# Second block: order of cuts at the openings, the merge and the index rounds, and the third branch's squares on ScalarE

## The chip, the cores and the metric

The kernel runs on one core of a Trainium2 chip. The metric is the device time of one execution in microseconds, the median of several.

## The reference, cut to what matters

The program computes two blocks, each of two layers, over 256 tokens of width 1024 in float32. The first block and its experts are not touched by the change. In the second block a layer l is:

```python
x = x + 0.5 * swiglu_2(rmsnorm(x, norm_g[l, 0]), ffn_w_gate[l, 0], ffn_w_up[l, 0], ffn_w_down[l, 0])
x = x + hybrid_mixer_2(rmsnorm(x, norm_g[l, 1]), ...)
x = x + 0.5 * swiglu_2(rmsnorm(x, norm_g[l, 2]), ffn_w_gate[l, 1], ffn_w_up[l, 1], ffn_w_down[l, 1])

# hybrid_mixer_2
proj = h @ w_in            # 3272 columns of branches a, b, c, then 3 x 1024 gate columns
qa, ka = rope(rmsnorm(qa)), rope(rmsnorm(ka));  qi, ki = rope(qi), rope(ki)      # index heads
qb, kb = rope(rmsnorm(qb)), rope(rmsnorm(kb))
qc, kc = rope(rmsnorm(qc)), rope(rmsnorm(kc))   # third branch: 8 + 8 heads of 64, each normed by itself
lam = exp(sum(lp[0] * lp[1])) - exp(sum(lp[2] * lp[3])) + lam_init
o_a, o_b, o_c = dsa_attention(...), moba_attention(...), diff_attention(..., lam, ...)
merged = sigmoid(ga) * (o_a @ w_a) + sigmoid(gb) * (o_b @ w_b) + sigmoid(gc) * (o_c @ w_c)
return merged @ w_out
```

## The kernel before, in words

**Split products.** Every large product is made of three float32r products. A weight is cut into a high part (a cast by ScalarE, `hi_cut`, L1977) and a low part (raw minus high, by VectorE, `lo_cut`, L1190), and `three` (L557 to L559) multiplies high by high, low by high and high by low. The columns (the transposed activations, xT) are cut in the same way, by `hi_tile` (ScalarE) and `lo_tile` (VectorE).

**Steps.** The work is a list of steps of 512 weight columns by 1024 rows (`PHASES`): a half feed-forward ("half", 11 steps with gate and up columns), "in2" (7 steps, the last of 200 columns), "gate2" (6 steps), "merge2" (2), "out2" (2), and the second half feed-forward. A step's weights come in two halves of 1 MB, called first and second half here. The raw buffer (`rawg`) holds one step. SyncE loads a half of the next step as soon as `lo_cut` has read that half of this step (`load_step`, semaphore s_lo). The cut buffers hold two steps, so `hi_cut` of step s also waits until step s-2 is multiplied. TensorE does a step as two pieces (token tile 0, then tile 1) of 24 matmuls each; a piece also waits until VectorE or ScalarE has read the results of the piece two before it (`await_read`).

**Order.** Each engine's instructions stand in one queue, in the order in which the Python functions emit them. VectorE's is written in `vector_engine_after` (half, opening, in2, index, mix2, merge2, opening, out2, half), ScalarE's in `scalar_engine_after`, TensorE's in `tensor_engine_after`. POOL makes the roots (a power of -0.5).

**Openings.** `scalar_open` and `vector_open` stand where a new norm begins. They cut the transposed columns of tile 1 and the weights of the phase's second step. For "half" and "in2" (which are not in `BY_TILE`) the order is: first half of the weights, columns of tile 1, second half of the weights; ScalarE's sums of squares (`square`) stand after the first half and at the end. For "in", "out" and "out2" both halves stand ahead of the columns.

**in2.** `vector_linear` emits for each step i: `lo_cut` of the next step, the reads of the two pieces into Z (`read_scaled_to`, L1204), then the next part of the generator `vector_prepare_2`. That generator norms and turns (rope) branch a and the index heads, branch b, and at last branch c: `head_squares(C2Q, 16)` (two multiplications and two reductions of 128x1024, L1338 and L1339) after step 5, a root on POOL, then `head_scale` and the turn after step 6. The cut of the first gate2 step stands between them, ahead of the reads of step 6.

**Index rounds.** In nine rounds (`tensor_index`, `scalar_index`, `vector_index`) TensorE transposes one index head, scores the one before it, and does one half piece (12 matmuls) of gate2. ScalarE cuts the gate weights (`scalar_gates`), copies the transposed head and applies Relu. VectorE adds the scores (L1549) and cuts the low parts (`lo_gates`). After them come 21 rounds of attention heads ("mix2").

**merge2.** The last of four groups of attended columns (`turn_attended`, `hi_attended`, `lo_attended` with j = 3) is transposed amid the first piece of merge2. Before it come the other three groups. In the old order VectorE cuts both halves of the second merge2 step ahead of that last group; ScalarE casts them behind its own part of the group. Then ScalarE applies Sigmoid to the gates (L2135).

Of the kernel before, what the change touches and what calls it, by code (L numbers as in the profile page):

```python
# [10 lines left out]
SEQ, D = 256, 1024  # L11
NT = SEQ // P
KT = D // P
CH = 512
# [25 lines left out]
ROT2 = 16  # L40
# [128 lines left out]
def program(nc, A, C, out):  # L169
    ctx = ExitStack()  # L170
    with ctx:
# [135 lines left out]
        s_own, s_open = sem("own_norm_scaled"), sem("gates_opened")  # L307
        s_lam, s_lame = sem("lambda_sums"), sem("lambda_exps")
        s_added = sem("residual_added")
        s_moe_rt, s_moe_sc, s_moe_e, s_moe_x = sem("router_cut"), sem("router_scored"), sem("choice_gap"), sem("choice_exp")  # L310
        s_moe_hh, s_moe_ch, s_moe_rk, s_moe_go = sem("tokens_hi_cut"), sem("choices_ready"), sem("ranks_summed"), sem("routed")
        s_again = sem("ranks_lowered")
# [918 lines left out]
                V.wait_ge(s_open, 2 * dict((STEP["merge2", l], l) for l in range(DEPTH))[s] + t + 1)  # L1231
            read_merge(s, i, t)

        def vector_linear(name, read=None, beside=(), next_cut=True, first_cut=True):
            pieces = iter(beside)
            n = dict(PHASES)[name]
            for i in range(n):
                s = STEP[name] + i
                if (next_cut or i < n - 1) and (first_cut or i > 0):
                    lo_cut(s + 1)  # L1240
                if read is not None:
                    for t in range(NT):
                        V.wait_ge(s_mm, POS[s][t] + 1)
                        read(s, i, t)
                next(pieces, None)
            for _ in pieces:
                pass
# [40 lines left out]
        def vector_open(name):  # L1288

            s = STEP[TAKES[name]] + 1  # L1290
            lo_cut(s, (0,))
            if TAKES[name][0] in BY_TILE:
                lo_cut(s, (1,))
            lo_tile(name, 1, gain_of(name))
            if TAKES[name][0] not in BY_TILE:
                lo_cut(s, (1,))

        def lo_columns(name, r, x=None):
            n = 4 * TURN[name] + r
# [39 lines left out]
                settle(V.tensor_reduce(ss[:, t * heads:(t + 1) * heads], sq.rearrange("p (h d) -> p h d", d=HD), AX.X, ALU.add))  # L1339
            V.tensor_scalar(ss[:, 0:n], ss[:, 0:n], 1.0 / HD, 1e-6, ALU.mult, ALU.add).then_inc(s_sums, 1)  # L1340

        def head_scale(c0, heads, gains, n):
            need_root(n)
            for t in range(NT):
                x = Z[:, t, c0:c0 + heads * HD].rearrange("p (h d) -> p h d", d=HD)
                settle(V.tensor_tensor(x, x, rs[:, t * heads:(t + 1) * heads].unsqueeze(2).to_broadcast([P, heads, HD]), ALU.mult))
                for h0, nh, row in gains:
                    y = x[:, h0:h0 + nh, :]
                    settle(V.tensor_tensor(y, y, row.unsqueeze(1).to_broadcast([P, nh, HD]), ALU.mult))
# [81 lines left out]
        def vector_prepare_2(l):  # L1431

            def gain(j):
                return pb[:, j * HD:(j + 1) * HD]

            def arrived(i):
                await_read(V, STEP["in2", l] + i, 1)

            def turn_by_angles(c0, nh):
                for t in range(NT):  # L1440
                    rotate(heads3(Z[:, t, :], c0, nh), nh, ROT2 // 2, rope2[:, t, :, :], [rawd[:, j, CH:] for j in range(2)])
            n = ROOT["prep2", l]
            yield
            V.wait_ge(s_rowp, 32 * DEPTH + 32 * (l + 1))
            arrived(1)
            head_squares(A2Q, 5)
            yield
            head_scale(A2Q, 5, [(0, 4, gain(0)), (4, 1, gain(1))], n)
            for c0, nh in ((A2Q, 5), (IQ, 9)):
                turn_by_angles(c0, nh)  # L1450
            for t in range(NT):
                i = V.tensor_scalar(Z[:, t, IW:IW + IDX_HEADS], Z[:, t, IW:IW + IDX_HEADS], (IDX_HEADS * HD) ** -0.5, None, ALU.mult)
            settle(i)
            V.engine_nop().then_inc(s_ready, 1)
            yield
            arrived(3)
            head_squares(B2Q, 8)
            yield
            head_scale(B2Q, 8, [(0, 4, gain(2)), (4, 4, gain(3))], n + 1)
            turn_by_angles(B2Q, 8)  # L1460
            V.engine_nop().then_inc(s_ready, 1)
            yield
            arrived(5)
            head_squares(C2Q, 16)
            for j in range(2):
                i = V.tensor_tensor_reduce(S[:, 64 * j:64 * j + HD], pb[:, 512 + 2 * j * HD:512 + (2 * j + 1) * HD],
                                           pb[:, 512 + (2 * j + 1) * HD:512 + (2 * j + 2) * HD], 1.0, 0.0, ALU.mult, ALU.add,
                                           lam[:, j:j + 1])
            i.then_inc(s_lam, 1)
            yield  # L1470
            yield
            head_scale(C2Q, 16, [(0, 8, gain(4)), (8, 8, gain(5))], n + 2)
            turn_by_angles(C2Q, 16)
            V.wait_ge(s_lame, l + 1)
            settle(V.tensor_tensor(lam[:, 4:5], lam[:, 3:4], lam[:, 2:3], ALU.subtract))
            V.tensor_scalar(lam[:, 4:5], lam[:, 4:5], -lambda_init(l), None, ALU.add).then_inc(s_ready, 1)
            V.wait_ge(s_ready, DEPTH + 3 * l + 3)

        def vector_heads(name, beside=()):
            heads, h0, n0 = HEADS[name[0]], HEAD[name], QKTURN[name]  # L1480
# [59 lines left out]

        def vector_index(l):
            n0 = IDX_HEADS * l
            for i in range(IDX_ROUNDS):
                h = i - 1
                if h >= 0:
                    V.wait_ge(s_irelu, n0 + h + 1)
                    for t in range(NT):
                        x = ISC[:, t, seen(t)]
                        i_ = V.scalar_tensor_tensor(x, PR[:, h % 2, t, seen(t)], Z[:, t, IW + h:IW + h + 1],  # L1549
                                                    x if h > 0 else cmask[:, t, seen(t)], ALU.mult, ALU.add)  # L1550
                    i_.then_inc(s_iused, 1)
                    V.wait_ge(s_iused, n0 + h + 1)
                lo_gates(l, i)

        def take_largest():
            for r in range(TOPK // 8):
# [16 lines left out]
        def vector_mix2(l):  # L1573
            heads, h0 = mixer2_heads, HEAD["mix2", l]
            largest = take_largest()
            for i, (_, b_, _, d_) in rounds(heads):
# [48 lines left out]
                if i < 9:  # L1625
                    next(largest, None)
                lo_gates(l, IDX_ROUNDS + i)
            lo_cut(STEP["merge2", l] + 1)
            lo_attended(l, 3)

        def lo_attended(l, j):
            ks = slice(*((2, 4), (4, 6), (6, 8), (0, 2))[j])
# [311 lines left out]
        def vector_engine_after():  # L1944
            lo_cut(STEP["half", 0, 0])
            for t in range(NT):
                for m in range(2):
                    settle(V.bn_stats(st[:, t, m, :], U[:, t, m * CH:(m + 1) * CH]))
                vector_norm(("ln2", 1), t)
            lo_tile(("half", 0, 0), 0, gain_of(("half", 0, 0)))  # L1950
            for l in range(DEPTH):
                vector_half(l, 0)
                vector_open(("in2", l))
                vector_linear(("in2", l), read_scaled_to(Z, ("in2", l)), beside=vector_prepare_2(l), first_cut=False)
                vector_index(l)
                vector_mix2(l)
                vector_pair(("merge2", l), read_merge2, after=("merged2", l))
                vector_open(("merged2", l))
                vector_pair(("out2", l), read_add, after=("half", l, 1))
                vector_half(l, 1)  # L1960
# [52 lines left out]
        def scalar_open(name, steps=1):  # L2013

            s = STEP[TAKES[name]]
            hi_tile(name, 0, gain_of(name))
            if steps == 2:
                hi_cut(s)
            hi_cut(s + 1, (0,))
            if TAKES[name][0] in BY_TILE:  # L2020
                hi_cut(s + 1, (1,))
            if name in RMS:
                square(name, 0)
            hi_tile(name, 1, gain_of(name))
            if TAKES[name][0] not in BY_TILE:
                hi_cut(s + 1, (1,))
            if name in RMS:
                square(name, 1)

# [8 lines left out]
        def scalar_heads(name):  # L2038
            heads, h0, n0 = HEADS[name[0]], HEAD[name], QKTURN[name]
            lag = lag_of(heads)  # L2040
            for i, (a, b_, c_, _) in rounds(heads):
# [13 lines left out]
                if b_ is not None:  # L2055
# [8 lines left out]
                    for t in range(NT):  # L2064
                        i_ = K.activation(PR[:, b, t, :], x[:, t, :], ACT.Exp, bias=rs[:, 4 * b + t:4 * b + t + 1], scale=f,
                                          accum_out=ss[:, c4 + t:c4 + t + 1])
                    i_.then_inc(s_ex, 1)

        def scalar_gates(l, r):

# [27 lines left out]
        def scalar_mix2(l):  # L2098
# [3 lines left out]
            for i, (a, b_, c_, _) in rounds(heads):  # L2102
# [24 lines left out]
                    i_.then_inc(s_ex, 1)  # L2127
                if i > 17:
                    hi_attended(l, i - 18)
            hi_attended(l, HEAD_ROUNDS - 18)  # L2130
            hi_cut(STEP["merge2", l] + 1)
            K.preload_act_table(ACT.Sigmoid)
            for t in range(NT):
                await_read(K, STEP["gate2", l] + 5, t)
# [223 lines left out]
        def scalar_engine_after():  # L2358
            hi_cut(STEP["half", 0, 0])
            for l in range(DEPTH):  # L2360
                scalar_half(l, 0)
                scalar_open(("in2", l))
                scalar_linear(("in2", l), first_cut=False)
                K.wait_ge(s_lam, l + 1)
                K.activation(lam[:, 2:4], lam[:, 0:2], ACT.Exp).then_inc(s_lame, 1)
                scalar_index(l)
                scalar_mix2(l)
                scalar_open(("merged2", l), steps=2)
                scalar_half(l, 1, steps=2)
# [76 lines left out]
```

## Time and profile before

| | us |
|---|---|
| median of 3 executions (3112.15 to 3138.29) | 3114.02 |
| the profiled execution | 3117.62 |
| its span, first to last instruction | 3116.3 |
| TensorE busy in it | 2920.8 |

The profile is of one execution. A line of a timeline gives the start, the duration, the engine, the line of the kernel, the operation, the tiles written and read, the count of merged instructions, and in brackets how long the engine had been idle and which instruction ended the wait. Matmuls overlap: one that shows 0.39 us starts 0.23 us after the one before it. The granted clock (PEclk) is 1.00 where TensorE runs at 2.4 GHz and 0.50 where it runs at 1.2 GHz. "DVE" is VectorE, "ACT" ScalarE, "SPq" SyncE's queue.

### The profile page before, as it was taken

Reading aid. Unit: us, or ns where it says so; the run is one execution under the profiler, and the core shown is the slowest. Engines: PE = TensorE matmul, PEld = TensorE weight load, DVE = VectorE, ACT = ScalarE, POOL = GpSimd, SP = SyncE. Lnnn points to the kernel's source line nnn. Section 1 sums busy time; section 2 is a strip of 40 time slices with the busy share of each in tenths; the row PEclk is TensorE's granted clock in tenths of the full one; section 3 lists DMA queues with packets and bytes.
Section 4 is the critical chain, followed back from the end, with each engine's and each line's share of the span. In section 5 each row is a group of like instructions: output and inputs, shape, how many; then the busy total and the mean of one; then the engine's idle time right before and its main releaser. Section 6 shows DMA issues by size and latency. Waiting matters only on the chain. (4 is left out here: it accounts for less than half of the span.)

```text
span 3116.3 us, 36476 instructions
## 1 busy us (share of the span) xinstructions
PE 2920.8 (94%) x13923; PEld 2408.5 (77%) x13923; DVE 2066.5 (66%) x2742; ACT 1561.7 (50%) x1944; POOL 128.8 (4%) x139
## 2 busy tenths in 40 slices
PE   6999899899997999999999879999899999999899
PEld 5777778777776888888888658877678788867787
DVE  4777554567746888988889654586654544775544
ACT  2453343245334777777777543435444443355433
POOL 2000000110000000000000000010000000100000
PEclk9999999999997999999999989999999999999999
DMA  7425355453444999999999556543355555432563
GB/s 194 158 82 197 112 193 187 130 188 107 160 174 163 348 332 358 364 355 336 332 370 359 188 178 200 163 159 106 115 183 182 185 180 189 150 131 87 168 197 122
DMA packets 302404, 629.48 MB, mean 202 GB/s; under 512 B 19768, under 2 KB 136560, under 8 KB 302224
## 3 DMA queue, kind: packets, MB, share of 16 engines
q1 hardware_dynamic: 281952, 553.52, 51.0%
q10 hardware_dynamic: 15248, 58.72, 5.5%
q0 software_dynamic: 5024, 14.82, 2.2%
q8 instruction: 114, 1.87, 0.2%
q14 instruction: 66, 0.54, 0.1%
HBM read 625.94 MB, written 1.05 MB: 201 GB/s over the span
## 5 line engine op out<-in xcount | busy, mean ns | idle before, releaser
L557 PE MATMUL bank<-w_hi,xT_hi 128*128 128x512 f32 (+2 forms) x2544 | 1008.4, 396 | 74.4 <-DVE w_lo L1190 22.4
L559 PE MATMUL bank<-w_hi,xT_lo 128*128 128x512 f32 (+2 forms) x2544 | 985.8, 388 | 0.0
L558 PE MATMUL bank<-w_lo,xT_hi 128*128 128x512 f32 (+2 forms) x2544 | 984.8, 387 | 0.0
L1190 DVE TENSOR_TENSOR w_lo<-raw_gu,w_hi 128x2048 fp32r<-128x2048 f32 (+1 forms) x266 | 595.5, 2264 | 255.1 <-ACT w_hi L1977 254.2
L1977 ACT CAST w_hi<-raw_gu 128x2048 fp32r<-128x2048 f32 (+1 forms) x266 | 495.7, 1889 | 478.4 <-DMA raw_gu<-in_w_in 143.6
L557 PEld LDWEIGHTS bank<-w_hi,xT_hi 128*128 128x128 f32 x2544 | 484.3, 190 | 185.0 <-issue 51.6
L559 PEld LDWEIGHTS bank<-w_hi,xT_lo 128*128 128x128 f32 x2544 | 483.2, 190 | 99.1
L558 PEld LDWEIGHTS bank<-w_lo,xT_hi 128*128 128x128 f32 x2544 | 484.8, 191 | 91.1 <-issue 1.0
L1654 DVE TENSOR_TENSOR down_lo<-raw_down,down_hi 128x2048 fp32r<-128x2048 f32 x55 | 126.1, 2293 | 311.6 <-ACT down_hi L2168 311.6
L2168 ACT CAST down_hi<-raw_down 128x2048 fp32r<-128x2048 f32 x55 | 104.9, 1908 | 242.2 <-PE bank L728 242.2
L1744 DVE TENSOR_TENSOR w_lo<-gates,w_hi 128x1024 fp32r<-128x1024 f32 (+1 forms) x150 | 168.8, 1170 | 1.0 <-ACT w_hi L2211 0.8
L1744 DVE TENSOR_TENSOR w_lo<-raw_gu,w_hi 128x1024 fp32r<-128x1024 f32 (+1 forms) x146 | 161.9, 1155 | 0.2
L2211 ACT CAST w_hi<-gates 128x1024 fp32r<-128x1024 f32 (+1 forms) x150 | 146.4, 1012 | 14.1 <-PE bank L559 13.2
L2211 ACT CAST w_hi<-raw_gu 128x1024 fp32r<-128x1024 f32 (+1 forms) x146 | 140.3, 1001 | 13.5 <-PE bank L559 12.8
L728 PE MATMUL bank<-down_hi,hiddenT_hi 128*128 128x512 f32 x440 | 136.8, 392 | 4.9 <-DVE hiddenT_lo L1675 4.9
L462 POOL TENSOR_TENSOR rstd<-sums,minus_half 128x1 f32<-128x1 f32 (+5 forms) x32 | 61.2, 1911 | 1871.2 <-DVE sums L1315 1427.6
L728 PE MATMUL bank<-down_hi,hiddenT_lo 128*128 128x512 f32 x440 | 136.5, 392 | 0.0
L728 PE MATMUL bank<-down_lo,hiddenT_hi 128*128 128x512 f32 x440 | 136.4, 391 | 0.0
L557 PE MATMUL bank<-w_hi,stretchT_hi 128*128 128x512 f32 x288 | 113.0, 392 | 0.0
L558 PE MATMUL bank<-w_lo,stretchT_hi 128*128 128x512 f32 x288 | 112.7, 391 | 0.0
L559 PE MATMUL bank<-w_hi,stretchT_lo 128*128 128x512 f32 x288 | 112.5, 391 | 0.0
L2163 ACT ACTIVATE scratch<-bank,rstd 128x256 f32<-128x256 f32 x88 | 41.3, 469 | 121.2 <-PE bank L559 121.2
(352 smaller groups left out, 3969.2 us busy)
## 6 DMA issues: line engine op xcount, KB each, us to landing
raw_gu<-in_w_in SPq DMA_DIRECT2D x168, 512.0 KB, 4.6
raw_down<-in_ffn_w_down ACTq DMA_DIRECT2D x55, 1024.0 KB, 5.0
raw_gu<-in_moe_w_gu SPq DMA_DIRECT2D x90, 512.0 KB, 7.2
raw_gu<-in_ffn_w_gate SPq DMA_DIRECT2D x88, 512.0 KB, 4.3
raw_gu<-in_ffn_w_up SPq DMA_DIRECT2D x88, 512.0 KB, 5.6
gates<-in_moe_w_gu SPq DMA_DIRECT2D x82, 512.0 KB, 6.4
gates<-in_moe_w_down SPq DMA_DIRECT2D x66, 512.0 KB, 6.0
raw_gu<-in_moe_w_down SPq DMA_DIRECT2D x48, 512.0 KB, 5.9
```

The lines of the kernel that those rows point to most:

```text
L462: Q.tensor_tensor(rs[:, c0:c0 + width], ss[:, c0:c0 + width], mhalf[:, 0:width], ALU.pow).then_inc(s_root, 1)
L557: T.matmul(acc, ah[:, tok], bh, start=start, stop=False)
L558: T.matmul(acc, ah[:, tok], bl, start=False, stop=False)
L559: return T.matmul(acc, al[:, tok], bh, start=False, stop=stop)
L728: mm = T.matmul(bank[2 * t + m][:, :], x[:, k, tok], w[:, k, m * CH:(m + 1) * CH], start=i == 0 and k == 0 and x is hh and w is dh, stop=i ...
L1190: V.tensor_tensor(wl[:, par, 4 * u:4 * u + 4, 0:width], rawg[:, 4 * u:4 * u + 4, 0:width], wh[:, par, 4 * u:4 * u + 4, 0:width].bitcast(F3 ...
L1654: V.tensor_tensor(dl[:, :, :], rawd[:, :, :], dh[:, :, :].bitcast(F32), ALU.subtract).then_inc(s_lod, 1)
L1744: V.tensor_tensor(CUT_LO[p % CUT_RING][:, cs], RAW[p % RAW_RING][:, cs], CUT_HI[p % CUT_RING][:, cs].bitcast(F32), ALU.subtract).then_inc( ...
L1977: K.copy(wh[:, par, 4 * u:4 * u + 4, 0:width], rawg[:, 4 * u:4 * u + 4, 0:width]).then_inc(s_hi, 1)
L2163: K.activation(SG[:, t, :], bank[4 + t][:, 0:HCH], ACT.Silu, scale=scale).then_inc(s_si, 1)
L2168: K.copy(dh[:, :, :], rawd[:, :, :]).then_inc(s_hid, 1)
L2211: K.copy(CUT_HI[p % CUT_RING][:, cs], RAW[p % RAW_RING][:, cs]).then_inc(q["hi"], 1)
```

## The change

Five edits, all in the second block (the openings are shared code, but for the phases in `BY_TILE` the order that comes out is the old one):

1. Openings of "half" and "in2": the columns of tile 1 come ahead of both halves of the second step's weights, on VectorE and ScalarE; ScalarE's first `square` stands ahead of them too.
2. in2: `lo_cut` of step 6 moves from the head of step 5's turn into the branch b part of step 4 (between scale and turn).
3. Third branch: the squares are taken by ScalarE (`square_third`, one ACTIVATE a tile into U), one ahead of and one behind its cast of the first gate2 step. VectorE's sums, scales and turns of this branch leave in2 and are dealt out over the index rounds (`vector_prepare_third`).
4. merge2, VectorE: the second step's first half, the last group of columns, the second half.
5. merge2, ScalarE: both halves of the second step ahead of the last group of columns.

```diff
@@ def vector_linear(name, ..., first_cut=True, cut_beside=()):
-                if (next_cut or i < n - 1) and (first_cut or i > 0):
+                if (next_cut or i < n - 1) and (first_cut or i > 0) and i + 1 not in cut_beside:
                     lo_cut(s + 1)
@@ def vector_open(name):
             s = STEP[TAKES[name]] + 1
-            lo_cut(s, (0,))
             if TAKES[name][0] in BY_TILE:
-                lo_cut(s, (1,))
+                lo_cut(s)
             lo_tile(name, 1, gain_of(name))
             if TAKES[name][0] not in BY_TILE:
-                lo_cut(s, (1,))
+                lo_cut(s)
@@ def vector_prepare_2(l):
             head_scale(B2Q, 8, [(0, 4, gain(2)), (4, 4, gain(3))], n + 1)
+            lo_cut(STEP["in2", l] + 6)
             turn_by_angles(B2Q, 8)
             V.engine_nop().then_inc(s_ready, 1)
             yield
-            arrived(5)
-            head_squares(C2Q, 16)
...
-            head_scale(C2Q, 16, [(0, 8, gain(4)), (8, 8, gain(5))], n + 2)
-            turn_by_angles(C2Q, 16)
+        def vector_prepare_third(l):
+            n = ROOT["prep2", l] + 2
+            for t in range(NT):
+                V.wait_ge(s_third, NT * l + t + 1)
+                i = V.tensor_reduce(ss[:, t * 16:(t + 1) * 16], U[:, t, :].rearrange("p (h d) -> p h d", d=HD), AX.X, ALU.add)
+            settle(i)
+            V.tensor_scalar(ss[:, 0:NT * 16], ss[:, 0:NT * 16], 1.0 / HD, 1e-6, ALU.mult, ALU.add).then_inc(s_sums, 1)
+            yield
+            yield
+            for t in range(NT):
+                head_scale(C2Q, 16, [(0, 8, pb[:, 4 * HD:5 * HD]), (8, 8, pb[:, 5 * HD:6 * HD])], n, (t,))
+                yield
+            for t in range(NT):
+                rotate(heads3(Z[:, t, :], C2Q, 16), 16, ROT2 // 2, rope2[:, t, :, :], [rawd[:, j, CH:] for j in range(2)])
+                yield
             V.wait_ge(s_lame, l + 1)
             settle(V.tensor_tensor(lam[:, 4:5], lam[:, 3:4], lam[:, 2:3], ALU.subtract))
@@ def vector_index(l):
                 lo_gates(l, i)
+                next(third, None)
@@ def vector_mix2(l):
-            lo_cut(STEP["merge2", l] + 1)
+            lo_cut(STEP["merge2", l] + 1, (0,))
             lo_attended(l, 3)
+            lo_cut(STEP["merge2", l] + 1, (1,))
@@ def scalar_open(name, steps=1):
-            hi_cut(s + 1, (0,))
             if TAKES[name][0] in BY_TILE:
-                hi_cut(s + 1, (1,))
+                hi_cut(s + 1)
             if name in RMS:
                 square(name, 0)
             hi_tile(name, 1, gain_of(name))
             if TAKES[name][0] not in BY_TILE:
-                hi_cut(s + 1, (1,))
+                hi_cut(s + 1)
@@ def square_third(l, t):
+            await_read(K, STEP["in2", l] + 5, t)
+            K.activation(U[:, t, :], Z[:, t, C2Q:C2Q + D], ACT.Square).then_inc(s_third, 1)
@@ def scalar_mix2(l):
+            hi_cut(STEP["merge2", l] + 1)
             hi_attended(l, HEAD_ROUNDS - 18)
-            hi_cut(STEP["merge2", l] + 1)
@@ def scalar_engine_after():
-                scalar_linear(("in2", l), first_cut=False)
+                for i in range(2, 7):
+                    hi_cut(STEP["in2", l] + i)
+                square_third(l, 0)
+                hi_cut(STEP["gate2", l])
+                square_third(l, 1)
```

## Rows read from the trace of the kernel before

**Rows 1.** The page: its head, and one line of the DMA issues.
```profile
span 3116.3 us, 36476 instructions
...
raw_gu<-in_ffn_w_up SPq DMA_DIRECT2D x88, 512.0 KB, 5.6
```

**Rows 2.** Timeline of TensorE in the second block: its longest waits.
```profile
2085.22 0.79 PE L557 MATMUL bank<-w_hi,xT_hi 128*128 128x512 f32 x1 [5.72 <-DVE projected L1204]
...
2218.36 0.80 PE L557 MATMUL bank<-w_hi,down_hi 128*128 128x512 f32 x1 [7.60 <-DVE down_lo L1635]
...
2249.46 0.76 PE L557 MATMUL bank<-w_hi,xT_hi 128*128 128x512 f32 x1 [3.03 <-DVE w_lo L1190]
...
2279.93 0.77 PE L557 MATMUL bank<-w_hi,xT_hi 128*128 128x512 f32 x1 [4.38 <-DVE xT_lo L1277]
...
2928.06 0.55 PE L557 MATMUL bank<-w_hi,xT_hi 128*128 128x512 f32 x1 [4.05 <-DVE xT_lo L1277]
```

**Rows 3.** Stretches: us, busy time and count by engine, PEclk, DMA share, GB/s.
```profile
2085.30:2093.80 8.50, 8.50 (x32) 6.36 (x33) 8.05 (x16) 5.20 (x6) 0.01 (x1) 0.80 0.49 185
2093.80:2123.78 29.98, 29.98 (x143) 22.10 (x142) 15.06 (x20) 15.92 (x28) 0.00 (x0) 1.00 0.42 141
...
2249.40:2252.00 2.60, 2.54 (x6) 2.08 (x7) 1.97 (x1) 1.57 (x3) 0.00 (x0) 0.50 0.49 121
```

**Rows 4.** Timelines at the end of in2: VectorE, ScalarE, TensorE, 2068 to 2090.
```profile
2068.68 1.89 DVE L1190 TENSOR_TENSOR w_lo<-raw_gu,w_hi 128x800 fp32r<-128x800 f32 x2
...
2073.76 0.75 DVE L1204 TENSOR_SCALAR projected<-bank,rstd 128x512 f32<-128x512 f32 x1 [2.53 <-PE bank L559]
2074.54 1.23 DVE L1338 TENSOR_TENSOR scratch<-projected 128x1024 f32<-128x1024 f32 x1
...
2079.95 4.54 DVE L1190 TENSOR_TENSOR w_lo<-raw_gu,w_hi 128x2048 fp32r<-128x2048 f32 x2
...
2078.91 1.90 ACT L1977 CAST w_hi<-raw_gu 128x2048 fp32r<-128x2048 f32 x1 [2.16 <-DMA raw_gu<-in_w_in]
...
2087.27 1.90 ACT L1977 CAST w_hi<-raw_gu 128x2048 fp32r<-128x2048 f32 x1 [4.95 <-DMA raw_gu<-in_w_in]
...
2089.71 0.63 PE L802 MATMUL bank<-ident,projected 128*64 128x128 f32 x4
```

**Rows 5.** Timelines of TensorE, SyncE, ScalarE and POOL at the opening of half 1, 2271 to 2289.
```profile
2271.78 1.04 PE L617 MATMUL bank<-ident,residual 128*128 128x128 f32 x8
...
2271.44 0.51 SPq L386 DMA_DIRECT2D raw_gu<-in_ffn_w_up  x1
...
2276.33 1.05 ACT L2011 ACTIVATE token_scratch<-residual 128x1024 f32<-128x1024 f32 x1
...
2282.45 1.27 POOL L469 TENSOR_SCALAR sums<-sums 128x1 f32<-128x1 f32 x1 [2.97 <-ACT token_scratch L2011]
...
2288.33 0.44 PE L739 MATMUL bank<-ident,scratch 128*128 128x128 f32 x2 [0.93 <-DVE scratch L1650]
```

**Rows 6.** Timelines at the end of mix2: SyncE's queue, ScalarE and VectorE, 2196 to 2222.
```profile
2196.02 7.42 SPq L386 DMA_DIRECT2D raw_gu<-in_w_branch  x4
...
2210.79 0.58 ACT L2143 CAST down_hi<-bank 128x512 fp32r<-128x512 f32 x1 [4.41 <-PE bank L836]
2211.28 3.70 ACT L1977 CAST w_hi<-raw_gu 128x2048 fp32r<-128x2048 f32 x2
...
2216.29 5.42 ACT L2135 ACTIVATE gates<-gates 128x3072 f32<-128x3072 f32 x2
...
2213.21 4.49 DVE L1190 TENSOR_TENSOR w_lo<-raw_gu,w_hi 128x2048 fp32r<-128x2048 f32 x2 [5.50 <-ACT w_hi L1977]
```

**Rows 7.** Timelines at the opening of in2: ScalarE, VectorE, TensorE, 2011 to 2018.
```profile
2011.11 1.96 ACT L1977 CAST w_hi<-raw_gu 128x2048 fp32r<-128x2048 f32 x1
...
2015.31 0.75 DVE L1204 TENSOR_SCALAR projected<-bank,rstd 128x512 f32<-128x512 f32 x1
...
2017.54 0.39 PE L557 MATMUL bank<-w_hi,xT_hi 128*128 128x512 f32 x1
```

More of the change, by code:

```diff
@@ L309, in program @@
         s_added = sem("residual_added")
+        s_third = sem("third_branch_squared")
         s_moe_rt, s_moe_sc, s_moe_e, s_moe_x = sem("router_cut"), sem("router_scored"), sem("choice_gap"), sem("choice_exp")
@@ L1232, in read_merge2, with vector_linear @@
             read_merge(s, i, t)
-        def vector_linear(name, read=None, beside=(), next_cut=True, first_cut=True):
+        def vector_linear(name, read=None, beside=(), next_cut=True, first_cut=True, cut_beside=()):
             pieces = iter(beside)
@@ L1340, in head_squares, with head_scale @@
             V.tensor_scalar(ss[:, 0:n], ss[:, 0:n], 1.0 / HD, 1e-6, ALU.mult, ALU.add).then_inc(s_sums, 1)
-        def head_scale(c0, heads, gains, n):
+        def head_scale(c0, heads, gains, n, tiles=range(NT)):
             need_root(n)
-            for t in range(NT):
+            for t in tiles:
                 x = Z[:, t, c0:c0 + heads * HD].rearrange("p (h d) -> p h d", d=HD)
@@ L1477, in vector_prepare_2 @@
             V.wait_ge(s_ready, DEPTH + 3 * l + 3)
+            yield
         def vector_heads(name, beside=()):
@@ L1542, in vector_index @@
             n0 = IDX_HEADS * l
+            third = vector_prepare_third(l)
             for i in range(IDX_ROUNDS):
@@ L1953, in vector_engine_after @@
                 vector_open(("in2", l))
-                vector_linear(("in2", l), read_scaled_to(Z, ("in2", l)), beside=vector_prepare_2(l), first_cut=False)
+                vector_linear(("in2", l), read_scaled_to(Z, ("in2", l)), beside=vector_prepare_2(l), first_cut=False, cut_beside=(6,))
                 vector_index(l)
@@ L2067, in scalar_heads, with square_third @@
                     i_.then_inc(s_ex, 1)
+        def square_third(l, t):
+            await_read(K, STEP["in2", l] + 5, t)
+            K.activation(U[:, t, :], Z[:, t, C2Q:C2Q + D], ACT.Square).then_inc(s_third, 1)
         def scalar_gates(l, r):
```

## Prediction

> **What bounds the kernel now.** I read the page's head first, then TensorE's timeline through the second block, then the stretches, and at last the timelines of ScalarE and VectorE at each place where TensorE stood still. The span is 3116.3 us [rows 1], and TensorE is busy for 2920.8 of it (the table above). In the second block its matmuls follow one another at 0.23 us but for a few waits, so what the change is worth is what it takes out of those waits. Per layer there are five over 1 us: 5.72 between in2 and gate2, released by VectorE's last reads of in2; 7.60 inside merge2's first piece, released by the last group of cut columns; 3.03 in out2, released by a low cut; 4.38 at the opening of the second half feed-forward, released by tile 1's cut columns [rows 2]; and one of 1.30 amid in2, which no edit touches. The second layer repeats them 648 us later, to 0.05 us, but for the 4.38, which is 4.05 there [rows 2].
>
> A wait costs more than its length. After the one of 3.03 the clock was granted at 0.50, the 1.2 GHz level, for 2.6 us [rows 3]: matmuls start 0.43 us apart there and 0.23 at 2.4 GHz, so some seven of them lose 1.4 us. All four long waits are followed by such a stretch (0.76 to 0.80 us for the first matmul behind the wait [rows 2]).
>
> **End of in2 (edits 2 and 3).** The chain behind the 5.72 is VectorE's: read of step 5 until 2074.5, then two multiplications and two reductions of 1.23 each for branch c's squares, the lambda sums, two cuts (4.54 for both), two small reads [rows 4]. The four squares, 5.0 us, leave. The cuts then start as soon as ScalarE's casts allow. ScalarE may cast gate2's first half when TensorE has done step 5, which the read's release at 2073.76 shows, and when the data is there. The cut of step 6, 1.89 for two halves at 2068.68, moves ahead of the 1.9 us turn of branch b, so both halves of gate2's first step are fetched 1.9 earlier; before, the second half's cast began at 2078.91 on its DMA [rows 4], so now near 2077.0. ScalarE: new square (priced by the same shape, 1.05 [rows 5]) at 2071.3 to 2072.4, first cast 2073.8 to 2075.7, second cast 2077.0 to 2078.9, second square to 2080. VectorE: cuts 2075.7 to 2077.9 and 2078.9 to 2081.1, reads to 2081.9. TensorE would restart at 2081.9 in place of 2085.2.
>
> What is late next is a DMA. The freed first half triggers the load of the next gate weights, whose cast stands in ScalarE's queue ahead of the first index copy: cut end 2082.2, cast at 2087.27 on the DMA, 5.0 us later, then the copy, then the transposes at 2089.71 [rows 4]. With that cut ending at 2077.9 the cast starts at 2083.0 and the transposes at 2085.5. This holds whether the first half piece runs at one clock or the other. **Gain 4.2 a layer.** From below: if the second half of the weights comes at its old time, 2.5; from above, the whole wait and its slow stretch, 7.1.
>
> The rest of branch c goes to the index rounds. Its old stretch shows 8.05 us of VectorE work in 8.50; the rounds behind it show 15.1 in 30.0 with TensorE never idle [rows 3]. Added are two reductions (2.4), two scales (2.7 each), two turns (1.3 each) and small ones, 11 us in all, so about 24 of 38. Queued behind the new wait for ScalarE's squares are the score additions, which need ScalarE's Relu anyway. Rounds 2 and 3 hold 5.7 us of VectorE work against TensorE's 4.3, but a Relu needs only the additions of two rounds before. I count nothing; without that slack it is a rival below.
>
> One rule speaks against edit 3. The Trainium skill, page "ScalarE: Activation LUTs", section "What ACT_TABLE_LOAD costs", gives about 2.66 us for every change to another set of functions. Square already runs directly behind a cast, at 2276.33, with no load ahead [rows 5], so this trace shows no such change for it. By the rule, with Square outside the active set, the first cast would be 1.4 late and the total an estimated 3087.
>
> **merge2 (edits 4 and 5).** TensorE stopped at 2210.8. Before: ScalarE's part of the columns 2210.79, its two casts 2211.28 to 2215.0, VectorE's two cuts 2213.21 to 2217.6, then the columns' low part, 0.68 [rows 6]. ScalarE had been idle for 4.41 ahead of 2210.79, since 2206.4. The two casts take 3.70 and fit there if the data has landed: the last of the four loads was issued by 2203.4 [rows 6], and 4.5 to 5.6 later is 2207.9 to 2209.0. I take the early end: casts until 2210.1. VectorE cuts the first half 2208.3 to 2210.5, and the columns at 2211.4 to 2212.1. TensorE restarts at 2212.1, not 2218.36: 6.2, and with a wait of 1.4 in place of 7.6 no slow stretch, 1.5. The second half's cut ends at 2214.3, needed at 2215.0. Next late are the gates: Sigmoid, 2.7 us a tile, now starts at 2212.7 and ends at 2215.4; the first merge's reads end at 2219.0, just where TensorE wants the bank. **Gain 7.7 a layer**, from 6.0 (late data, low clock kept) to 8.5. out2 behind it moves as a whole: its 3.03 is DMA, cast and cut in a ring that starts with its own first cut.
>
> **Opening of the second half (edit 1).** TensorE transposed tile 1 at 2271.78, but ScalarE stood in front of a cast whose data came at 2274.5, and cut the columns behind it. Now the columns are cut by ScalarE until 2274.4 and by VectorE until 2275.7, its first part by 2274.6; the first piece ended at 2275.5, so the 4.38 and its slow stretch go. Next late: second half of the weights, issued 2271.4, landed 5.6 later [rows 1, 5] at 2277.0 to 2277.6; cast to 2279.5; square; table load; and POOL's root of tile 1, which ends 1.9 after its start at 2280.6 (1.27 [rows 5], and a power). Silu and product of tile 1 end at 2283.6. The second product's transposes stood at 2288.33 [rows 5], now at 2283.7. **Gain 4.6 a layer**, from 2.5 (data 2 us later) to 5.9 (no new wait); TensorE itself is ready at 2280.9, so a new wait of 2.2 appears.
>
> **The other openings (edit 1).** Where nothing was late the order costs. At in2 ScalarE's cast began at 2011.11 for the second half; now both casts stand there, until 2014.9, and VectorE's cuts end at 2017.5, so the first read (0.7, at 2015.31 before) ends at 2018.2, while TensorE wants that bank at 2017.54 [rows 7]: **0.7 lost a layer**, from 0 to 2.5. The first halves of the next steps are fetched 6 us later; the slack there is 1.0 us. At the first half feed-forwards the same shift only meets the table load and the root: 0.15 lost each.
>
> **Sum.** Per layer 4.2 + 7.7 + 4.6 - 0.7 - 0.15 = 15.65, twice 31.3. The clock takes some back: new waits of 1.5 to 2.2 sit at three places a layer and may or may not bring 1.4 us each, while out2's may lose its slow stretch; I set 1.3 for all. 30.0 remains. Against the profiled execution (3117.6, span 3116.3) that is 3087.6; it lay 3.6 above the median of 3114.0, so I forecast **3084.0**. 1% is 31.1 us, about what a measurement of this kernel tells from no change, so the forecast lies on that edge.
>
> **Rivals.** *Kinder clock:* the new waits bring no slow stretch and out2's goes too, 31.3 + 2.8 + 1: 3079. For it: those waits are short. Against: 3.03 was enough in both layers. *Index rounds eat it:* VectorE's heavy rounds hold up additions and cuts for 4.2 a layer: 3092.4. For: 5.7 against 4.3 in two rounds running. Against: half of VectorE's time there is free [rows 3]. *Weights late:* columns first means weights later; 1.5 us a phase in six openings is 9: 3093. For: slack of only 1.0 in in2. Against: half of the openings had more. *Slower:* the clock stays at 1.2 GHz through the index rounds, since the first piece is now followed by a fresh wait of 1.7 for ScalarE's copy, and small transposes. A half piece of 12 matmuls then costs 2.4 more; 9 pieces in 2 layers are 43, so 3084 + 43 = 3127; it decides from 13 of the 18 pieces on. Against: after the 5.72 the clock was back at 1.00 within 8.6 us and stayed [rows 3].
>
> The Trainium skill, page "TensorE: Matmul & The Clock Gate", section "A second HAM failure mode: psum-queue depth-cycling", says that frequent brief idles between groups of matmuls make the clock swing between its levels. It would give the last rival; the stretch of 30 us at 1.00 with the same small groups between pieces [rows 3] speaks against it.
>
> **How the numbers follow.** Forecast 0.62 (3079 to 3090, of it 0.28 below 3082.9), kinder clock 0.14, index rounds 0.10, weights late 0.10, slower 0.04. Range 3075 to 3097: it takes in both middling rivals and the bounds of the unknown prices, and leaves out the slow one. Faster by over 1%: 0.28 + 0.14 = 0.42; within 1%: 0.54; slower: 0.04.
>
> **What would show it.** Waits of TensorE near 2.5 and 1.7 around the first gate2 piece, 1.4 in merge2, about 2.2 ahead of the second half's first transposes, a new one of 0.7 at in2, out2's unchanged; no wait from VectorE in the index rounds. A cast of merge2's second step that waits for a DMA, or a wait over 3 us anywhere new, would prove the sum wrong.

## The result, and the profile after

| | before | changed |
|---|---|---|
| median of 20 executions, us | 3120.7 | 3111.0 |
| fastest, us | 3108.8 | 3084.4 |
| ratio changed to before | | 0.9942, 95% interval 0.9918 to 0.9965 |
| span of the profiled execution | 3116.3 [rows 1] | 3104.2 |
| from the first matmul of the second block to the end | 1308.5 | 1284.0 |

The change makes the kernel 0.6% faster, where 1.0% was forecast. The two kernels' instructions are the same, engine by engine, in the first block, and differ from 1810 us on. So the trace can be read in two parts, at the matmul that ends TensorE's longest wait. It is the same one in both traces; the changed kernel's is shown here, with its page's head.

```profile
span 3104.2 us, 36482 instructions
```

```profile
1820.18 1.12 PE L618 MATMUL bank<-ident,residual 128*128 128x128 f32 x4 [23.63 <-DVE residual L1325]
```

In the kernel before it starts at 1807.81. The second block therefore takes 3116.3 - 1807.8 = 1308.5 before and 3104.2 - 1820.2 = 1284.0 after: **24.5 us gained where the change is, and 12.4 lost where nothing was changed**. The loss has a place: stretches of the first block, changed kernel, then kernel before (columns as in [rows 3]).

```profile
161.85:192.57 30.72, 30.72 (x132) 26.32 (x130) 15.18 (x42) 15.16 (x44) 0.00 (x0) 0.50 0.00 1
```

```profile
162.57:181.70 19.13, 19.06 (x146) 16.52 (x147) 15.95 (x44) 14.93 (x46) 0.00 (x0) 1.00 0.01 1
```

The same small matmuls run at 1.00 (2.4 GHz) before; after a wait of 0.89, which stands there in both kernels, they run at 0.50 (1.2 GHz) for 30.7 us in the changed kernel's profile. That alone costs 13.6 us between the same two matmuls on either side.

The waits of TensorE in the second block of the changed kernel, which answer to [rows 2]:

```profile
2031.11 0.50 PE L558 MATMUL bank<-w_hi,xT_hi 128*128 128x512 f32 x1 [0.61 <-DVE projected L1205]
...
2095.01 0.49 PE L558 MATMUL bank<-w_hi,xT_hi 128*128 128x512 f32 x1 [1.48 <-DVE projected L1205]
...
2099.74 0.63 PE L803 MATMUL bank<-ident,projected 128*64 128x128 f32 x4 [1.71 <-ACT scratch L2111]
...
2223.86 0.50 PE L558 MATMUL bank<-w_hi,down_hi 128*128 128x512 f32 x1 [1.40 <-DVE down_lo L1654]
...
2253.47 0.47 PE L558 MATMUL bank<-w_hi,xT_hi 128*128 128x512 f32 x1 [2.85 <-DVE w_lo L1191]
...
2287.14 0.44 PE L740 MATMUL bank<-ident,scratch 128*128 128x128 f32 x2 [1.94 <-DVE scratch L1669]
...
2921.99 0.44 PE L740 MATMUL bank<-ident,scratch 128*128 128x128 f32 x2 [1.62 <-DVE scratch L1669]
```

The 5.72 is now 1.48 and 1.71, the 7.60 is 1.40, the 4.38 is gone with 1.94 behind it (1.62 in the second layer), and 0.61 is new at in2. The 1.71, the 1.94 and the 1.62 are followed by new stretches at 1.2 GHz; the first two:

```profile
2100.60:2104.00 3.40, 3.40 (x10) 2.27 (x9) 0.75 (x2) 2.61 (x4) 2.33 (x1) 0.50 0.00 0
2288.40:2291.80 3.40, 3.40 (x10) 2.65 (x8) 2.67 (x2) 1.18 (x2) 0.00 (x0) 0.51 1.04 333
```

Both traces hold the same 13,923 matmuls in the same order, so the start of any one can be compared. The step before the index transposes, for instance: they stood at 2089.71 [rows 4], 281.90 behind the block's first matmul; now 2099.74 - 1820.18 = 279.56. Done for each part, in us (minus is gained; half 0 and half 1 are the first and the second half feed-forward, and the inner transposes are those ahead of a half feed-forward's second product):

| part of a layer | forecast | layer 1 | layer 2 |
|---|---|---|---|
| half 0 | +0.15 | +0.42 | +0.52 |
| in2, up to its end | +0.7 | +1.25 | +0.90 |
| end of in2 to the second index transposes | -4.2 | -4.00 | -4.35 |
| index rounds and mix2 | 0 | +1.67 | +0.06 |
| merge2 | -7.7 | -7.51 | -7.63 |
| out2 | 0 | +0.01 | +0.27 |
| opening of half 1, to its inner transposes | -4.6 | -4.65 | -4.72 |
| rest of half 1 | 0 | +1.61 | +1.64 |
| sum | -15.65 | -11.20 | -13.31 |

### The profile page after: what moved, and what is told of

It is laid out like the page before. It is cut to its first block and busy times, and to the rows that moved or that the text cites. A ratio compares the mean times of both kernels' runs of the same rounds, so it can differ in the third digit from the quotient of the medians.

```text
span 3104.2 us, 36482 instructions
## 1 busy us (share of the span) xinstructions
PE 2929.7 (94%) x13923; PEld 2414.4 (78%) x13923; DVE 2061.1 (66%) x2738; ACT 1567.9 (51%) x1948; POOL 129.2 (4%) x139
## 5 line engine op out<-in xcount | busy, mean ns | idle before, releaser
L2234 ACT CAST w_hi<-gates 128x1024 fp32r<-128x1024 f32 (+1 forms) x150 | 146.4, 1012 | 14.1 <-PE bank L560 13.2
```

Of the source, the lines that this page charges most:

```text
L2234: K.copy(CUT_HI[p % CUT_RING][:, cs], RAW[p % RAW_RING][:, cs]).then_inc(q["hi"], 1)
```

## The experiments

"Second block" is the time from that first matmul to the end, read from each kernel's profile. It is 1308.5 before and 1284.0 changed. Two pairs of profiles of one kernel, below, differ in it by 0.3 and 2.0 us.

**The changed kernel again** (no edit).

> The changed kernel as it is, a second time. I call the time from the first matmul behind TensorE's 23 us wait (1807.8 before, 1820.2 after) to the end of the span the second block's length: 1308.5 us before, 1284.0 after. Theory (the change acts in the second block alone; what the first block does is chance): the length comes out at 1284.0 +- 3, and the 30.7 us stretch at 1.2 GHz that began at 161.85 in the changed kernel's profile is there or not independent of it, so the times of both kernels fall into two groups some 25 us apart. Rival (the gain is real only in that one profile): the length is within 5 us of 1308. Second rival (the change makes the slow stretch of the first block likelier): nearly every run of the changed kernel is in the upper group, nearly none of before.

Second block 1283.7. Its parts agree with the table above to 0.3 us, the new slow stretches included. The first block again had the long slow stretch, and a longer one (windows of this profile):

```profile
159.06:200.02 40.96, 40.96 (x175) 35.23 (x173) 19.27 (x53) 19.46 (x56) 0.00 (x0) 0.50 0.00 1
```

Six executions took 3090.9 to 3114.7, median 3105.1; ratio 0.9889 (0.9832 to 0.9946). Three of the six lay over 15 us above the fastest of the six, and 15 of the first twenty above theirs. Of 82 of the kernel before, one disturbed run apart, 40 did, each counted against the fastest of its own batch of runs. The times don't fall into two clean groups 25 us apart, as expected: the first twenty lie at 3084 to 3093 and at 3105 to 3122, and the slow stretch has many lengths. The time follows the granted clock closely: over the twenty runs of the changed kernel the correlation of time and mean clock is -0.99 (3084.4 at 0.981, 3122.3 at 0.969). The fastest of 82 against the fastest of 26 is 3108.8 against 3084.4, 24.4 us, which agrees with the 24.5 that the traces show in the second block. The rival that it was luck of one profile falls. For the second rival see "what stays open" below.

**The openings alone** (kernel before, edit 1).

VectorE's side of it; ScalarE's has the same form.

```diff
-            lo_cut(s, (0,))
...
             lo_tile(name, 1, gain_of(name))
...
-                lo_cut(s, (1,))
+                lo_cut(s)
```

> The kernel before with the new order at the openings alone (edit 1). The forecast had 4.6 gained at half 1, 0.7 lost at in2, 0.15 at half 0, a layer: the second block 7.5 us shorter, 1301.0. The profile after reads otherwise: a new slow stretch behind half 1's wait leaves 2.7 gained, in2 loses about 1.0 and half 0 about 0.75, so only 1.9 us for both layers, 1306.6. The time itself stays within 1%.

Second block 1309.0, time 0.9977 (0.9937 to 1.0016). Neither number was met, though the parts are as in the table: half 1 -5.1 and -4.8, then +1.6 and +1.6; in2 +1.8 and +1.0; half 0 +1.2 and +0.6. Behind the untouched 7.60 of merge2 the second layer's slow stretch was 10.2 us long instead of 6.8, and cost 1.2. **By itself edit 1 is worth nothing measurable**: what half 1 gains, the two other openings and the clock take.

**merge2 alone** (kernel before, edits 4 and 5).

> The kernel before with edits 4 and 5 alone. Theory: merge2 gains what it did in the whole change, 7.75 a layer, whatever stands ahead of it: second block 1293.0, wait of 1.4 in merge2's first piece, no slow stretch there. Rival (the casts are in time only because edits 2 and 3 shifted the loads): a wait of 3 or more and 1298 or more.

Second block 1294.8; merge2 -7.51 and -7.65, time 0.9888 (0.9835 to 0.9940). The wait is 1.40, and the first matmul behind it takes 0.50 and not 0.80 [rows 2]:

```profile
2207.52 0.50 PE L557 MATMUL bank<-w_hi,down_hi 128*128 128x512 f32 x1 [1.40 <-DVE down_lo L1636]
```

The rival falls: the casts are in time with nothing changed ahead. More than half of the whole gain is these four moved lines.

**in2 alone** (kernel before, edits 2 and 3).

> The kernel before with edits 2 and 3 alone. Theory: the 5.72 becomes two waits near 1.5 and 1.7, and a slow stretch behind the second comes by chance, 1.6 us: between 2.4 and 4.3 gained a layer, second block 1300 to 1304. The forecast's 4.2 a layer gives 1300.1. Rival (VectorE's heavier index rounds hold TensorE up): waits released by VectorE between 2090 and 2130, and under 2 gained a layer, 1305 or more.

Second block 1301.6, end of in2 -4.23 and -4.38, time 0.9938 (0.9900 to 0.9975). No slow stretch followed in either layer.

**Edit 2 alone, edit 3 alone** (kernel before). The line that edit 2 moves:

```diff
+            lo_cut(STEP["in2", l] + 6)
             turn_by_angles(B2Q, 8)
```

> The kernel before with edit 2 alone: the cut of in2's step 6 ahead of branch b's turn. Theory (the two edits work only together: VectorE's four squares still stand ahead of gate2's cuts): the wait of 5.72 stays within 0.3, second block 1307.5 to 1309. Rival (the earlier loads alone are worth something): 1306 or less.

> The kernel before with edit 3 alone: the squares on ScalarE, the cut of step 6 in its old place. Forecast's lower bound: the second half of gate2's first weights comes at its old time, the wait shrinks by 2.5 to near 3.3 instead of 1.5, and its slow stretch may stay. What the index transposes gain depends on the first half alone, which comes about 1 later than with both edits: 3 a layer in place of 4, second block 1302.5 to 1305. Rival (edit 2 does nothing): 1301.6, as in2_only.

Edit 2 alone: second block 1310.0, 1.0 over the expectation, which is less than two profiles of one kernel can differ by; the wait is unchanged. Time 0.9982 (0.9947 to 1.0017). Edit 3 alone: 1305.7, just over the expectation, time 0.9953 (0.9916 to 0.9990), with waits of 4.23 in layer 1 and 2.88 in layer 2 (timelines of TensorE of both kernels):

```profile
2084.39 0.80 PE L557 MATMUL bank<-w_hi,xT_hi 128*128 128x512 f32 x1 [5.71 <-DVE projected L1204]
```

```profile
2080.87 0.79 PE L558 MATMUL bank<-w_hi,xT_hi 128*128 128x512 f32 x1 [4.23 <-DVE projected L1205]
...
2727.47 0.55 PE L558 MATMUL bank<-w_hi,xT_hi 128*128 128x512 f32 x1 [2.88 <-DVE projected L1205]
```

Up to the index transposes edit 3 alone gains 0.71 and 3.02. The early cut, worth nothing by itself, gives 1301.6 in place of 1305.7 when the squares have left.

**More VectorE work in the index rounds** (changed kernel).

```diff
                 lo_gates(l, i)
                 next(third, None)
+                for j in range(2):
+                    settle(V.tensor_tensor(rawd[:, j, CH:], H[:, j, 0:CH], H[:, j, CH:], ALU.mult))
```

> The changed kernel with two more multiplications of 128x512 on VectorE in each index round, 0.7 us each, 12.6 us a layer, so that VectorE has 36 us of work in the 38 of the rounds; the output is the reference's. Theory (a Relu waits for the additions of two rounds before, so the rounds have slack): TensorE loses at most 3 us a layer, second block 1284 to 1290. Rival (the rounds were at their limit, the forecast's second rival): all of it shows, 8 or more a layer, 1300 or more, with waits of TensorE in the rounds released by ScalarE or VectorE.

Second block 1288.4: 4.4 lost for some 25 us of added work, time 0.9945 (0.9913 to 0.9977). Of the 4.4, 1.6 is a slow stretch behind the second index transposes of layer 2, which neither profile of the changed kernel has. Windows of this kernel and of the changed one, each from 0.56 behind the second index transposes over the same 159 matmuls, and then the loaded kernel's timeline of TensorE:

```profile
2106.36:2141.66 35.30, 35.30 (x159) 26.15 (x159) 31.20 (x48) 17.54 (x31) 3.07 (x1) 0.95 0.34 108
```

```profile
2100.30:2135.60 35.30, 35.30 (x159) 25.95 (x159) 23.46 (x38) 18.95 (x32) 2.63 (x1) 0.95 0.36 120
```

```profile
2145.88 0.60 PE L852 MATMUL bank<-ident,projected 128*64 128x128 f32 x4 [1.65 <-ACT scratch L2133]
```

VectorE is busy for 31.2 of 35.3 in the loaded kernel, and TensorE takes no longer for the same matmuls; it waits only at the end of the rounds, for 1.65 (1.75 in layer 2), on ScalarE. With the change's own load of 23.5 in 35.3, where the forecast had about 24 in 38, TensorE never waits. The rival "index rounds eat it" falls.

**The new order at half 1 alone** (changed kernel; half 0 and in2 opened as before).

```diff
+            late = TAKES[name][0] == "half" and TAKES[name][2] == 1
+            old = TAKES[name][0] not in BY_TILE and not late
...
+            if old:
+                hi_cut(s + 1, (0,))
...
+            if late:
+                hi_cut(s + 1)
```

> The changed kernel, with the new order of the openings at the second half feed-forward alone; half 0 and in2 have the old one. Theory: the new waits of 0.6 and 0.7 ahead of half 0's first inner transposes and of 0.6 at in2 are gone, 0.75 and about 1.0 a layer, and nothing else moves: second block 1280.5 +- 2. Rival (the earlier columns at in2 and half 0 also help something later): 1283 or more.

Second block 1277.1: 6.9 less than the changed kernel, where 3.5 was expected; time 0.9892 (0.9837 to 0.9947). Half 0 and in2 are back within 0.15 of before, which is 3.0. Most of the other 3.9 is two slow stretches fewer: none behind the second index transposes of layer 1, and none behind half 1's wait of layer 1, which this time was 1.23:

```profile
2279.14 0.44 PE L740 MATMUL bank<-ident,scratch 128*128 128x128 f32 x2 [1.23 <-DVE scratch L1675]
...
2910.99 0.44 PE L740 MATMUL bank<-ident,scratch 128*128 128x128 f32 x2 [1.87 <-DVE scratch L1675]
```

**The second square between the casts, the first index copy ahead of the cast, and both** (each on top of the last kernel).

```diff
             if late:
-                hi_cut(s + 1)
+                hi_cut(s + 1, (0,))
+                square(name, 1)
+                hi_cut(s + 1, (1,))
...
-                scalar_gates(l, i)
+                if i > 0:
+                    scalar_gates(l, i)
                 if i < IDX_HEADS:
...
+                if i == 0:
+                    scalar_gates(l, i)
```

> half1_only, with ScalarE's second square put between the two casts, where ScalarE waits 1.22 us for the data. Theory A (the chain square, table load, Silu, product sets the wait of 1.94): 1.2 a layer, second block 2.4 under half1_only, and 4 more if the slow stretch behind it goes. Theory B (VectorE's cut of the second half, which ends at 2286.05 in the changed kernel, stands ahead of the product): only 0.55 a layer, a wait of about 1.4 in its place, and the slow stretch stays: 1.1 under half1_only.

Second block 1273.4, 3.7 less, where theory B gave 1.1; time 0.9872 (0.9823 to 0.9921). The opening of half 1 gains 0.56 and 1.20 more and, in layer 2, the slow stretch goes (1.6). Theory B had the mechanism and not the size: the wait is 1.02 and not 1.4, and no slow stretch follows it. VectorE is where theory B put it (timelines of TensorE and VectorE of this kernel): the cut of the second half from 2272.10 to 2274.31, and the product right behind.

```profile
2274.84 0.44 PE L740 MATMUL bank<-ident,scratch 128*128 128x128 f32 x2 [1.02 <-DVE scratch L1675]
```

```profile
2272.10 2.29 DVE L1191 TENSOR_TENSOR w_lo<-raw_gu,w_hi 128x2048 fp32r<-128x2048 f32 x1 [0.55 <-ACT w_hi L2002]
2274.31 0.87 DVE L1675 SCALAR_TENSOR_TENSOR scratch<-bank,rstd,scratch 128x256 f32<-128x256 f32 x2
```

> half1_only, with ScalarE's first index copy ahead of the cast of the next gate weights. Theory (a DMA behind that cast sets the 1.7 ahead of the second index transposes): that wait goes entirely, 1.7 a layer, and in layer 1 the slow stretch behind it, 1.6: second block 3.4 to 5 under half1_only. Rival (the next wait takes its place, VectorE's heavier rounds or the late cast itself): under 1.5 in all, with a wait over 1 us within the next two rounds.

Second block 1272.7, 4.4 less; time 0.9880 (0.9826 to 0.9933). It gains 1.6 in each layer at the index transposes and loses 0.5 in all in the rounds behind them; the rest is a slow stretch of half 1 in layer 2, which the edit doesn't touch, so that part of the expectation was met by luck. The wait ahead of the second index transposes, 1.43 and 1.49 in the kernel that it is built on, is gone, since the copy now runs ahead of the DMA wait (timeline of ScalarE):

```profile
2083.36 0.56 ACT L2124 COPY scratch<-bank 64x512 f32<-64x512 f32 x1
2086.28 1.90 ACT L2002 CAST w_hi<-raw_gu 128x2048 fp32r<-128x2048 f32 x1 [2.35 <-DMA raw_gu<-in_w_in]
```

> half1_only with the second square between the casts and the first index copy ahead of the cast. The two act at places 180 us apart, so the gains add: theory B of square_between and the theory of copy_first give 4.5 to 6 under half1_only, near 1275; all of it the best of these kernels.

> The kernel of both a second time, for its time against the kernel before. Theory: second block 1269.9 +- 1.5 again, and the fastest runs near 3070; the median lies there or 25 us above, as the first block's slow stretch falls. Rival (its short second block was luck of the clock): 1274 or more, as the sum of the single edits says.

Second block 1269.9 and 1271.9, 14.1 and 12.1 under the changed kernel; the second lies 0.5 over the expectation of 1269.9 +- 1.5 and under the rival's 1274. Times: 0.9894 (0.9832 to 0.9956) and 0.9861 (0.9818 to 0.9904) of before, fastest 3070.1 and 3072.2. It is the best of these kernels by its second block and by its fastest run. By their medians the kernels are hardly told apart: 0.9872 with the square between the casts alone lies within the same range, and both intervals overlap the changed kernel's second one (0.9832 to 0.9946), though the later doesn't reach its first (0.9918 to 0.9965). The first block moves an execution by more than the 13 us at stake. In the second of its profiles the slow stretch there was 54.6 us long:

```profile
160.70:215.30 54.60, 54.29 (x232) 47.48 (x233) 25.36 (x70) 25.67 (x72) 0.00 (x0) 0.50 0.02 6
```

## Why the prediction was wrong

**What held.** The three large gains, each made of a chain read from the rows, and the term that was to stay: end of in2 4.2 against 4.0 and 4.35; merge2 7.7 against 7.5 and 7.6; half 1 4.6 against 4.65 and 4.7; and out2's 3.03, which stayed (2.85 and 3.17). The forecast named what would be late next, and it was. One wait was mis-sized without harm: 1.48 ahead of the first gate2 piece for about 2.5, because the second cast came 0.24 behind the first (the rows at 2089.99 below) and not 1.3; the DMA behind it set the sum of both. The forecast's list of waits over 1 us also lacks one of 1.01 ahead of out2, which is 1.01 in both kernels. At the end of in2 it is a DMA ahead of ScalarE's first index copy: a wait of 1.71 for 1.7. In merge2 the wait is 1.40 for 1.4. Timeline of ScalarE in the changed kernel, first the cast and the copy in the index rounds:

```profile
2097.31 1.90 ACT L1996 CAST w_hi<-raw_gu 128x2048 fp32r<-128x2048 f32 x1 [2.93 <-DMA raw_gu<-in_w_in]
2099.11 0.57 ACT L2111 COPY scratch<-bank 64x512 f32<-64x512 f32 x1
```

The copy ends at 2099.7, where the transposes start. In merge2 ScalarE casts while TensorE still works, and cuts the columns behind:

```profile
2217.98 3.71 ACT L1996 CAST w_hi<-raw_gu 128x2048 fp32r<-128x2048 f32 x2
2222.49 0.59 ACT L2166 CAST down_hi<-bank 128x512 fp32r<-128x512 f32 x1 [0.80 <-PE bank L837]
```

**The clock's remainder, the first step that failed.** The forecast took 1.3 for all new slow stretches together. Both profiles of the changed kernel have three: behind the second index transposes of layer 1, and behind half 1's wait in both layers. Each costs 1.6, 4.8 in all, 3.5 more than set. In nine profiles with the new order at half 1 its wait was 1.44 us or more in eleven places, and a slow stretch followed nine times; in the seven places where it was 1.23 or less, none did. Behind the second index transposes one followed all three waits of 1.67 or 1.71 and one of the nine between 1.34 and 1.58. Where the wait of 1.48 ahead of gate2 stood alone (copy first, both, both again: six layers), none followed, and none followed merge2's 1.40, so the length of a wait alone doesn't tell. The forecast allowed that they "may or may not bring 1.4 us each" and then set less than one of them for both layers. The Trainium skill, page "TensorE: Matmul & The Clock Gate", section "A second HAM failure mode: psum-queue depth-cycling", tells of a kernel in which brief idles between groups of matmuls were frequent enough that the clock swung between its two levels. This trace agrees only in part: stretches at 1.2 GHz did follow brief idles, but each of the new ones stands behind one wait (1.94, 1.62) or two (1.48 and 1.71), and the clock did not swing through the 35 us of small groups in the index rounds (mean granted clock 0.95 from 2100.30 to 2135.60, one stretch of 3.4).

**The other openings, mis-sized.** 0.15 was set for half 0 and 0.7 for in2; they cost 0.4 to 0.5 and 0.9 to 1.25. ScalarE and POOL at half 0 of layer 2 in the changed kernel:

```profile
2469.02 0.89 ACT L2022 ACTIVATE xT_hi<-bank,col_params 128x128 fp32r<-128x128 f32 x3 [3.30 <-PE bank L618]
...
2471.04 3.76 ACT L1996 CAST w_hi<-raw_gu 128x2048 fp32r<-128x2048 f32 x2
2474.65 1.11 ACT L2030 ACTIVATE token_scratch<-residual 128x1024 f32<-128x1024 f32 x1
```

```profile
2475.93 1.68 POOL L470 TENSOR_SCALAR sums<-sums 128x1 f32<-128x1 f32 x1 [9.24 <-ACT token_scratch L2030]
```

ScalarE stands idle for 3.30 where a cast used to fit, then does both casts ahead of the second square, and the root is late behind it. At in2 the forecast priced only the first read. The later weights cost 0.37 more in layer 1: a cast waits 2.20 for its DMA, the cut and the next read stand behind it, and TensorE takes up that bank at 2042.35, as the read ends (timelines of ScalarE, VectorE and TensorE, changed kernel). This is the forecast's rival "weights late", at a fraction of its price; with the old order at in2 it is gone (half 1 alone, within 0.03 of before).

```profile
2037.40 1.91 ACT L1996 CAST w_hi<-raw_gu 128x2048 fp32r<-128x2048 f32 x1 [2.20 <-DMA raw_gu<-in_w_in]
...
2039.34 2.29 DVE L1191 TENSOR_TENSOR w_lo<-raw_gu,w_hi 128x2048 fp32r<-128x2048 f32 x1 [1.82 <-ACT w_hi L1996]
2041.55 1.52 DVE L1205 TENSOR_SCALAR projected<-bank,rstd 128x512 f32<-128x512 f32 x2
...
2042.35 0.50 PE L558 MATMUL bank<-w_hi,xT_hi 128*128 128x512 f32 x1
```

The gain of the second block was forecast at 30.0 and measured at 24.5: 3.5 of the difference is the clock, 1.4 these two openings, and 0.6 small differences in the other parts.

**The base and the untouched part, where most of the miss lies.** This is the step that put the result outside the range. The median, 3111.0, lies 27.0 over the forecast of 3084.0: 5.5 of that is the second block, 6.7 is the base, which was a median of three executions (3114.0) where twenty gave 3120.7, and 14.8 is the rest of the program, since the medians of the two kernels differ by 9.7 and their second blocks by 24.5. The second block and the base alone would have given 3096.2, inside the range. The forecast put the untouched part at nothing, from one profile without the long slow stretch near 160 us, though its own three executions lay 26 us apart. Over 14 profiles of all kernels here, 8 had such a stretch, of 10 to 58 us, and in the first block no instruction differs. Between the same matmuls on either side it cost 4 to 26 us. The second block began at 1802.9 to 1810.4 in the six profiles without it and at 1804.7 to 1832.2 in the eight with it. The range of 22 us was made from the prices of the edits alone, and this term wasn't in it. That the fastest execution, 3084.4, meets the forecast is luck: it is 24.4 under the fastest before, not 30.

**Square on ScalarE.** The price of a change of function set, from the Trainium skill, page "ScalarE: Activation LUTs", section "What ACT_TABLE_LOAD costs", was left out of the sum. The trace shows no such change for Square: in the changed kernel's timeline of ScalarE neither square has a load ahead. The load stands behind the second, ahead of the exponentials, and the second block has eight loads in both kernels. Where a load does stand, it costs less here than the page's 2.66 us: from the square's end at 2092.86 to the exponentials at 2094.18 it takes 1.32.

```profile
2085.30 1.06 ACT L2090 ACTIVATE token_scratch<-projected 128x1024 f32<-128x1024 f32 x1 [6.52 <-DVE projected L1205]
2087.84 1.91 ACT L1996 CAST w_hi<-raw_gu 128x2048 fp32r<-128x2048 f32 x1 [1.49 <-PE bank L560]
2089.99 1.91 ACT L1996 CAST w_hi<-raw_gu 128x2048 fp32r<-128x2048 f32 x1 [0.24 <-DMA raw_gu<-in_w_in]
2091.81 1.05 ACT L2090 ACTIVATE token_scratch<-projected 128x1024 f32<-128x1024 f32 x1
2092.88 1.28 ACT L2392 ACT_TABLE_LOAD   x1
2094.18 0.20 ACT L2392 ACTIVATE lambda<-lambda 128x2 f32<-128x2 f32 x1
```

**What stays open.** Whether the change makes the first block's slow stretch likelier. Over 15 us above the fastest of the same kernel and batch lay 18 of 26 runs of the changed kernel and 7 of 10 of the loaded one, but only 7 of 30 of the four later kernels, 13 of 50 of the five with a part of the change, and 40 of 82 of the kernel before. Batch by batch the changed kernel had 15 of 20 against 6 of 19, then 3 of 6 against 13 of 23. Of the profiles, 7 of the 9 with the new order at half 1 had the long stretch, and 1 of the 5 without it. All have the same instructions in the first block, so no cause is seen, and these counts are too few to rule one out; no run was made that could force the stretch or prevent it. The stretch also doesn't explain every slow execution: the slowest of the kernel before lie up to 63 us above its fastest, and none of those was profiled.

## What to carry to other kernels

Follow each wait to the queue it stands in, and move what is ready ahead of what still has to arrive: merge2 gave half of the gain with four lines. An order that is right where the data is late (half 1) costs where it is early (half 0, in2), so shared code should ask which it is. And compare two traces from a common matmul in front of the change, before believing a median of a program whose untouched part moves by more than the gain.

## What the runs showed of the hardware

The same small matmuls ran at 1.00 in six profiles and at 0.50 for 10 to 58 us in eight, in seven of these behind a wait of 0.89 or 0.90 that the six have too, and in one already behind the wait of 1.06 ahead of it. Behind out2's wait of about 3 us a stretch at 1.2 GHz is nearly free: in three layers of the last kernels it didn't come, and out2 was only 0.2 to 0.4 us shorter there than in half 1 alone, no more than it varies between layers that have the stretch; there TensorE met a wait of 0.85 to 1.21 a dozen matmuls later instead, on the next low cut (one of them, from the timeline of TensorE with the square between the casts).

```profile
2876.59 0.50 PE L558 MATMUL bank<-w_hi,xT_hi 128*128 128x512 f32 x1 [0.85 <-DVE w_lo L1191]
```
